# Pool mixer: three norms moved into the expert gathers, bias added earlier, modulation on one engine

**Profiler page.** One profiled execution on the slowest core, in us unless ns is written; L12 is line 12 of the kernel. 1 busy time (PEld: TensorE's weight loads), 2 busy tenths in 40 slices (PEclk: granted clock), 3 DMA queues, 4 the chain that ended last, 5 costly groups with the idle time before them and its releaser, 6 DMA issues.

```text
span 4078.1 us, 54583 instructions
## 1 busy us (share of the span) xinstructions
PE 3548.6 (87%) x21557; PEld 2111.4 (52%) x21557; DVE 2614.5 (64%) x4992; ACT 1009.0 (25%) x2716; POOL 1209.9 (30%) x1196
## 2 busy tenths in 40 slices
PE   7988899799996999777777777679999989989998
PEld 4545565698865544233233232255555444548863
DVE  4855534777756666777677674566666566537765
ACT  1432221444412323333332332320000011520000
POOL 1023310435410333433333333222232320014442
PEclk8989999799988999999999999989999999999999
DMA  4146520000025999999999999711111441012233
GB/s 170 42 171 242 209 104 21 10 3 3 3 78 186 399 414 420 420 420 420 420 420 420 420 420 421 298 42 62 62 60 74 156 158 63 1 42 83 83 124 144
DMA packets 183165, 786.13 MB, mean 193 GB/s; under 512 B 12982, under 2 KB 75713, under 8 KB 107904
## 3 DMA queue, kind: packets, MB, share of 16 engines
q0 software_dynamic: 77264, 549.79, 32.7%
q1 hardware_dynamic: 105072, 230.76, 16.0%
q10 hardware_dynamic: 576, 2.10, 0.1%
HBM read 780.51 MB, written 2.10 MB: 192 GB/s over the span
## 4 chain that ended last, share of the span: by engine, by line
PE 52%; DMA 21%; DVE 11%; ACT 3%; issue 1%; POOL 0%; DVEq 0%; SPq 0%; ACTq 0%; POOLq 0%
PE bank L104 27%; DMA row<-in_experts,idxs 16%; PE bank L3156 7%; PE bank L2482 6%; DMA wring<-in_experts,idxs 4%; PE bank L2439 2%; DVE row L2674 2%; PE bank L987 1%; PE bank L968 1%; PE bank L1712 1%; PE bank L1686 1%; PE bank L1702 1%; DMA wring<-in_ffn_w_down 1%; DVE wring L2674 1%; DVE TT L1035 1%
## 5 line engine op out<-in xcount | busy, mean ns | idle before, releaser
L2482 PE MATMUL bank<-row,dg 128*128 128x512 f32 x1444 | 693.7, 621 | 210.6 <-ACT dg L2581 210.4
L2674 DVE CUSTOM_DVE_ANT_0 row<-row,bank 128x1024 f32<-128x1024 f32 x361 | 440.9, 1221 | 301.8 <-DMA row<-in_experts,idxs 282.1
L2482 PEld LDWEIGHTS bank<-row,dg 128*128 128x128 f32 x1444 | 273.1, 197 | 596.2 <-issue 583.0
L2732 POOL DMA_INDIRECT row<-in_experts,idxs x361 | 345.2, 956 | 623.3 <-PE bank L2482 559.1
L2482 PE MATMUL bank<-wring,dg 128*128 128x512 f32 x604 | 292.8, 618 | 70.7 <-ACT dg L2581 70.6
L104 PE MATMUL bank<-hT,wring 128*128 128x256 f32 (+1 forms) x864 | 284.2, 489 | 3.7 <-ACT sq L782 3.0
L3350 DVE TENSOR_TENSOR pad<-pad,bank 128x256 f32<-128x256 f32 (+2 forms) x396 | 154.1, 413 | 192.1 <-PE bank L104 184.9
L2572 ACT ACTIVATE act<-dots 128x2 f32<-128x2 f32 x256 | 52.0, 203 | 832.9 <-DVE dots L2674 832.9
L2674 DVE CUSTOM_DVE_ANT_0 wring<-wring,bank 128x1024 f32<-128x1024 f32 x151 | 184.4, 1221 | 114.0 <-DMA wring<-in_experts,idxs 106.2
L2482 PEld LDWEIGHTS bank<-wring,dg 128*128 128x128 f32 x604 | 114.8, 197 | 234.0 <-issue 227.0
L104 PEld LDWEIGHTS bank<-hT,wring 128*128 128x128 f32 x864 | 164.5, 191 | 118.8 <-issue 101.8
(11 more groups left out here) (585 smaller groups left out, 6616.2 us busy)
## 6 DMA issues: line engine op xcount, KB each, us to landing
wring<-in_ada_w SPq DMA_DIRECT2D x36, 2048.0 KB, 8.5
wring<-in_ffn_w_down SPq DMA_DIRECT2D x50, 1024.0 KB, 6.5
wring<-in_ffn_w_up SPq DMA_DIRECT2D x44, 1024.0 KB, 7.6
wring<-in_peer_w_query SPq DMA_DIRECT2D x16, 1024.0 KB, 11.4
wring<-in_w_in SPq DMA_DIRECT2D x7, 2048.0 KB, 8.3
wring<-in_attn_w_qkv SPq DMA_DIRECT2D x3, 2048.0 KB, 7.8
row<-in_experts,idxs POOLq DMA_INDIRECT x361, 24.8
wring<-in_ffn_w_down SPq DMA_DIRECT2D x10, 512.0 KB, 4.1
```

The source lines that it names most:

```text
L2482: ins = e.matmul(ks[half], self.dg[u % 4], self.places[self.slot[u]][:, 1024 + half * 512:1536 + half * 512], start=(x == 0), stop=(x == 127))
L2674: e.tensor_tensor_reduce(row, row, P.pairs[g % 2], 1.0, 0.0, MUL, ADD, self.dots[:, g % 2, x:x + 1]).then_inc(*V.up("pg_dot", j))
L2732: e.indirect_dma_start(self.places[r], None, P.i["experts"], bass.IndirectOffsetOnAxis(ap=idu[:, b, j % 128:j % 128 + 1], axis=0)).then_in ...
```

**Starting point.**

| what | value |
|---|---|
| median of 3 runs | 4088.48 us (4077.39 to 4091.12) |
| profiled execution, its own time | 4079.96 us |
| span of its profile | 4078.1 us |
| PE, DVE, ACT, POOL busy | 87%, 64%, 25%, 30% |
| moved by DMA | 786.13 MB, mean 193 GB/s |

**Computes.**

```python
# tail of the first block, per block of 128 tokens
y = sum over 128 experts e of gate_e * gelu(h . down[e]) * up[e]
x = rms_norm(x + gt2 * y, final_norm_g)

# second block, layer 0, for x with (sh1, sc1, g1, ...), for ctx with its own
h = rms_norm(x, norm_w[0, 0]) * (1 + sc1) + sh1
# pool mixer: four channel groups, windows 2, 4, 8, 16
mean = windowed mean of h over the tokens
y = (concat over groups g of (mean - h)[g] @ w[g] + b) * scale
x = x + g1 * y
h2 = rms_norm(x, norm_w[0, 1]) * (1 + sc2) + sh2     # enters the MLP
```

**Patch.**

- Blocks 5, 4 and 3 of the pool mixer (x blocks 3, 2, 1) get their mean square, root, scaling and shift inside the gathers of the last expert block, at steps 77 to 117; the mod rows of x (scale and shift, spread over the partitions by TensorE, kept by ScalarE) are made at steps 60 to 75. Three norms stay in the stage: block 2, and the two of ctx.
- The loads of the band table (2.7 MB) and of the bias are issued behind the last gather. ctx, the pool scale (twice, straight to where the gates are multiplied in) and the group matrices are loaded when the stage begins, and the first loads of the feed-forward weights wait until those have landed.
- x gets gate * scale * bias added beside the banded products, so the bias is no pass of its own behind the output products; the gate rows are read from PSUM without a copy.
- The modulation into h2T runs on ScalarE alone, eight tiles per block in place of four; VectorE does none of it.
- Buffers of the stage are laid out anew, so that they don't touch what the gathers use.

The diff, cut (`...` marks what is left out):

```diff
-        self.n01 = HiddenState(self, 0, 1, True, "pmix", "n01", "pm_x")
+        self.n01 = HiddenState(self, 0, 1, True, "pmix", "n01", "pm_x", alone=True)
...
+    EARLY = {77: 5, 91: 4, 105: 3}
...
+            if g == 3 and x in (64, 72):
+                P.cycle((0, 1))
+                P.pmix.row_pe(pe, 0, x == 72)
...
+            if g == 3 and x in (67, 75):
+                ac.wait_ge(*P.at("pq_sel", 0, 4))
+                P.pmix.row_keep(ac, 0, x == 75)
+            if g == 3 and x in self.EARLY:
+                P.pmix.square(ac, self.EARLY[x])
+            if g == 3 and x - 6 in self.EARLY:
+                P.pmix.root(ac, self.EARLY[x - 6])
...
+            if g == 3 and x == 60:
+                P.pmix.scale_dv(dv, V, 0)
+            if g == 3 and x - 4 in self.EARLY:
+                P.pmix.mean(dv, V, self.EARLY[x - 4])
+            if g == 3 and x - 10 in self.EARLY:
+                P.pmix.normed(dv, V, self.EARLY[x - 10])
+            if g == 3 and x - 12 in self.EARLY:
+                P.pmix.shifted(dv, V, self.EARLY[x - 12])
...
             e.indirect_dma_start(self.places[r], None, P.i["experts"], bass.IndirectOffsetOnAxis(
                 ap=idu[:, b, j % 128:j % 128 + 1], axis=0)).then_inc(*self.L[r].up("pg_row", j))
+        P.pmix.loads(po)
...
-        ac.wait_ge(*P.at(name, "turned", q, 1))
-        for c in range(4, 8):
-            e.activation(P.h2T[:, c, q * 128:(q + 1) * 128], P.ps(name, q, 1)[:, (c - 4) * 128:(c - 3) * 128], ACT.Identity,
-                         scale=self.As[v][:, c:c + 1], bias=m[:, sh + c:sh + c + 1, v]).then_inc(*A.up())
-        A.mark("free", name, q, 1)
+        for half in (0, 1) if self.alone else (1,):
+            ac.wait_ge(*P.at(name, "turned", q, half))
+            for c in range(4 * half, 4 * half + 4):
+                e.activation(P.h2T[:, c, q * 128:(q + 1) * 128], P.ps(name, q, half)[:, c % 4 * 128:c % 4 * 128 + 128], ACT.Identity,
+                             scale=self.As[v][:, c:c + 1], bias=m[:, sh + c:sh + c + 1, v]).then_inc(*A.up())
+            A.mark("free", name, q, half)
...
-    BLOCKS = (2, 3, 4, 5, 0, 1)
+    BLOCKS = (2, 0, 1)
 
     def __init__(self, P):
         super().__init__(P, "pmix", "experts")
-        self.hr = P.h2T.rearrange("p c t -> p (c t)").rearrange("p (b n) -> p b n", b=6)
+        low, ex = P.top, P.experts
+        self.hr = [P.h2T.rearrange("p c t -> p (c t)")[:, n * 1024:n * 1024 + 1024] for n in (1, 2, 0)]
+        self.hr += [P.rout.h2[:, n] for n in (1, 2, 3)]
+        P.top = low + 256
         self.dT = P.mem("dT", 8 * T, 8, T)
+        self.pw = P.mem("pw", 2048, 8, 256)
         self.band = P.mem("band", 4 * BAND, 4, BAND)
...
+    def loads(self, po):
+
+        i, e = self.P.i, po.e
+        e.dma_start(self.band, i["pband"].rearrange("p (g n) -> p g n", g=4)).then_inc(*self.L[0].up("pool_band"))
+        e.dma_start(self.pb, i["pool_b_2"][0].partition_broadcast(128)).then_inc(*self.L[2].up("pool_b"))
 
     def po(self, po):
         super().po(po)
         i, e = self.P.i, po.e
         e.dma_start(self.P.cx, i["ctx_2"][0].rearrange("(b p) n -> p b n", p=128)).then_inc(*self.Lc.up("ctx2"))
-        e.dma_start(self.band, i["pband"].rearrange("p (g n) -> p g n", g=4)).then_inc(*self.L[0].up("pool_band"))
+        for v in range(2):
+            e.dma_start(self.gr[v], i["pool_scale_2"][0].partition_broadcast(128)).then_inc(*self.L[3].up("pool_scale"))
         e.dma_start(self.pw, i["pool_w_2"][0].rearrange("g (a p) n -> p (g a) n", p=128)).then_inc(*self.L[1].up("pool_w"))
-        e.dma_start(self.psc, i["pool_scale_2"][0].partition_broadcast(128)).then_inc(*self.L[3].up("pool_scale"))
-        e.dma_start(self.pb, i["pool_b_2"][0].partition_broadcast(128)).then_inc(*self.L[2].up("pool_b"))
+
+    def scale_dv(self, dv, V, v):
+        P, e = self.P, dv.e
+        e.tensor_scalar(self.As[v], P.modT[1][:, 8:16, v], 1.0, None, ADD).then_inc(*V.up())
+        dv.wait_ge(*V.now())
+        e.tensor_tensor(self.As[v], self.As[v], P.nw2[:, 0:8], MUL).then_inc(*V.up("pm_As", v))
+
+    def mean(self, dv, V, b):
+        st = self.st
+        dv.wait_ge(*self.P.at("pm_sq", b))
+        dv.e.tensor_scalar(st[:, b:b + 1], st[:, b:b + 1], 1.0 / D, 1e-6, MUL, ADD).then_inc(*V.up("pm_mean", b))
+
+    def normed(self, dv, V, b):
+        P, e, st, v = self.P, dv.e, self.st, 1 if b < 2 else 0
+        dv.wait_ge(*P.at("pm_rt", b))
+        e.reciprocal(st[:, 12 + b:13 + b], st[:, 6 + b:7 + b]).then_inc(*V.up())
+        dv.wait_ge(*P.at("pm_sc_row", v))
+        dv.wait_ge(*V.now())
+        e.scalar_tensor_tensor(out=self.hr[b], in0=self.rows(b), scalar=st[:, 12 + b:13 + b], in1=self.Ar[v],
+                               op0=MUL, op1=MUL).then_inc(*V.up("pm_normed", b))
+
+    def shifted(self, dv, V, b):
+        v = 1 if b < 2 else 0
+        dv.wait_ge(*self.P.at("pm_sh_row", v))
+        dv.wait_ge(*self.P.at("pm_normed", b))
+        dv.e.tensor_tensor(self.hr[b], self.hr[b], self.Br[v], ADD).then_inc(*V.up("pm_hr", b))
 
     def dv(self, dv):
         super().dv(dv)
-        P, e, V, st, m = self.P, dv.e, self.V, self.st, self.P.modT[1]
+        P, e, V = self.P, dv.e, self.V
+        self.scale_dv(dv, V, 1)
+        for b in self.BLOCKS:
+            self.mean(dv, V, b)
+            self.normed(dv, V, b)
+            self.shifted(dv, V, b)
+        dv.wait_ge(*P.at("pool_scale"))
         for v in range(2):
-            e.tensor_scalar(self.As[v], m[:, 8:16, v], 1.0, None, ADD).then_inc(*V.up())
-            dv.wait_ge(*V.now())
-            e.tensor_tensor(self.As[v], self.As[v], P.nw2[:, 0:8], MUL).then_inc(*V.up("pm_As", v))
-        for b in self.BLOCKS:
-            v = 1 if b < 2 else 0
-            dv.wait_ge(*P.at("pm_sq", b))
-            e.tensor_scalar(st[:, b:b + 1], st[:, b:b + 1], 1.0 / D, 1e-6, MUL, ADD).then_inc(*V.up("pm_mean", b))
-            dv.wait_ge(*P.at("pm_rt", b))
-            e.reciprocal(st[:, 12 + b:13 + b], st[:, 6 + b:7 + b]).then_inc(*V.up())
-            dv.wait_ge(*P.at("pm_rows", v))
-            dv.wait_ge(*V.now())
-            e.scalar_tensor_tensor(out=self.hr[:, b], in0=self.rows(b), scalar=st[:, 12 + b:13 + b], in1=self.Ar[v],
-                                   op0=MUL, op1=MUL).then_inc(*V.up())
-            dv.wait_ge(*V.now())
-            e.tensor_tensor(self.hr[:, b], self.hr[:, b], self.Br[v], ADD).then_inc(*V.up("pm_hr", b))
-        dv.wait_ge(*P.at("pool_scale"))
-        dv.wait_ge(*P.at("pm_gates"))
+            for n in range(2):
+                cs = slice(n * 512, n * 512 + 512)
+                dv.wait_ge(*P.at(f"pm_gate{v}", n))
+                e.tensor_tensor(self.gr[v][:, cs], self.gr[v][:, cs], P.ps(f"pm_gate{v}", n), MUL).then_inc(*V.up("free", f"pm_gate{v}", n))
+        dv.wait_ge(*P.at("pool_b"))
+        dv.wait_ge(*V.now())
+        bias = self.Ar
         for v in range(2):
-            e.tensor_tensor(self.gr[v], self.gr[v], self.psc, MUL).then_inc(*V.up())
+            e.tensor_tensor(bias[v], self.gr[v], self.pb, MUL).then_inc(*V.up("pm_bias"))
+        P.n01.scales_dv(dv)
         for c in range(8):
             dv.wait_ge(*P.at("pm_d", c))
             e.tensor_copy(self.dT[:, c, 0:NC], P.ps("pm_d0", c)[:, 0:NC]).then_inc(*V.up("free", "pm_d0", c))
-        dv.wait_ge(*P.at("pool_b"))
-        P.n01.scales_dv(dv)
+            if c < 6:
+                dv.wait_ge(*P.at("pm_bias"))
+                e.tensor_tensor(self.rows(c), self.rows(c), bias[1 if c < 2 else 0], ADD).then_inc(*V.up("pm_based", c))
         for b in range(6):
             xb = self.rows(b)
             dv.wait_ge(*P.at("pm_y", b))
+            dv.wait_ge(*P.at("pm_based", b))
             dv.wait_ge(*V.now())
             for half in range(2):
                 cs = slice(half * 512, half * 512 + 512)
-                e.tensor_tensor(self.tmp[:, cs], P.ps("pm_y", b, half), self.pb[:, cs], ADD).then_inc(*V.up("free", "pm_y", b, half))
-            dv.wait_ge(*V.now())
-            e.tensor_tensor(self.tmp, self.tmp, self.gr[1 if b < 2 else 0], MUL).then_inc(*V.up())
+                e.tensor_tensor(self.tmp[:, cs], P.ps("pm_y", b, half), self.gr[1 if b < 2 else 0][:, cs], MUL).then_inc(*V.up("free", "pm_y", b, half))
             dv.wait_ge(*V.now())
             e.tensor_tensor(xb, xb, self.tmp, ADD).then_inc(*V.up("pm_x", 1, b))
-            if b >= 2:
-                P.n01.modulate_dv(dv, b - 2)
             P.n01.rows_dv(dv, b)
-        for b in (4, 5):
-            P.n01.modulate_dv(dv, b)
+
+    def square(self, ac, b):
+        P = self.P
+        if b == 0:
+            ac.wait_ge(*P.at("ctx2"))
+        ac.e.activation(self.hr[b], self.rows(b), ACT.Square, accum_out=self.st[:, b:b + 1]).then_inc(*P.experts.A.up("pm_sq", b) if b > 2 else self.A.up("pm_sq", b))
+
+    def root(self, ac, b):
+        P, st = self.P, self.st
+        ac.wait_ge(*P.at("pm_mean", b))
```

(84 more changed lines are left out.)

**After the run.** Change in run time: -0.39%.

Over 12 runs each, the kernel before took 4083.91 us (median; 4077.39 to 4098.93) and the changed one 4069.26 us (4063.5 to 4093.24). The medians lie 14.7 us apart; the ratio is 0.9961, 95% interval 0.9946 to 0.9975: 10 to 22 us faster. The profiled execution took 4068.61 us, its span 4066.8 us, where that of before was 4078.1 us. These runs of one kernel differ by up to 30 us, and the longest have the lowest clock: of the changed kernel, the run of 4063.5 us had a mean granted clock of 0.955, that of 4093.24 us one of 0.947.

A forecast was written before the change was run, and what follows sets the result against it. No engine is full between the last gathers and the feed-forward stage; one chain of hand-overs sets the end. Norms 9 + bias 7.6 - modulation 4.2 = 12.4 us, from 4088.5 to about 4076 us, 80% range 4064 to 4088.

The forecast's parts named there:

- Norms: Start of the stage up to the banded products: three norms hide in the last gathers, products start near 2648.2, 9 us gained.
- Landing of ctx: Load of ctx at the stage's start: about 6 us instead of 9.3, as feed-forward weights wait behind it, landing near 2640.7.
- Bias: Loop behind the output products: one VectorE pass leaves, each block about 5.05 us instead of 6.3, 7.6 us gained.
- Modulation: ScalarE's eight tiles per block fit inside the loop, but 24 tiles take 8.7 us behind the last root: 4.2 us lost.
- Banded products: Between norms and output products: they take 19.75 us either way, with room on VectorE for the bias additions.
- The other side: End of the experts: band table loads and square roots between Gelus delay it some 16 us, time about 4092 us.

**Why the prediction was right, and in which step it was wrong.**

The forecast was a fall of 12.4 us, from 4088.5 to 4076 us: 9 us from the norms and 7.6 from taking the bias pass out of the loop behind the output products, less 4.2 for the modulation on ScalarE alone. Measured were 4083.91 to 4069.26 us, 14.7 us between the medians, ratio 0.9961 (0.9946 to 0.9975); in the traces the span fell by 11.3 us. The forecast time is 6.7 us too high, and 4.6 us of that is its starting point: 4088.5 was the median of three runs, and twelve gave 4083.9.

**The main cause** is a shorter chain of VectorE and ScalarE between the last expert and the feed-forward stage: from the end of the final norm to the first feed-forward product the profile shows 77.4 us in place of 89.1. Three things pay for it. With the three early norms alone put back into the stage, the stretch of the norms grew from 13.84 to 20.25 us; with the bias pass alone put back behind the products, the stretch of the output products grew from 41.6 to 49.2 us; with the feed-forward weights alone sent at once, beside ctx, the stretch of the norms grew to 17.18 us.

- *Norms: said 9 us, measured 9.34.* The step was that three norms, made early, hide in gathers that the DMA paces at 420 GB/s, and that the landing of ctx then sets the start of the products. Both hold: the last gather landed in 26.01 us (before 26.02), and VectorE idled 3.08 us for ctx. Of the 9.34 us, 6.4 went when the three norms were put back. The other 2.9 stayed with all six norms in the stage: the mod rows of x were ready there, and the first scaling began 1.88 us into the stage and not 5.15. The forecast counted from the landing of ctx and so had both in one number. The landing is part of this gain: with the three norms early but ctx landing after 9.1 us, the stretch was only 6.0 us shorter than before.
- *Landing of ctx: said 6 us, measured 5.7.* With the feed-forward weights sent at once it took 9.1 us. As it took 9.3 us before, with the band table beside it too, moving the band table away was not enough to make it short; holding the weights back as well was what did.
- *Bias: said 7.6 us, measured 7.56* when the bias pass was put back. The step was that one pass of VectorE leaves each of the six blocks, and that the wait for ScalarE's square then stands bare. Both hold: every block went from 6.3 to 5.05 us, in which VectorE is busy 3.57 us and idles 1.22 us for the square.
- *Modulation: said -4.2 us, measured -3.7.* The step was that ScalarE's doubled work fits inside the loop and piles up behind the last block. With the modulation shared by both engines again, and all else as changed, the output stretch took 37.9 us in place of 41.6, and a block the same 5.05 us. The 24 tiles behind the last root ran at 0.35 us each, a little faster than the 0.36 reckoned. The change would be better without this part by the traces; the whole times (ratios 0.9967 and 0.9961) can't tell the two apart.
- *Banded products: said "19.75 us either way", measured 21.16.* This is the step that failed, by 1.4 us: a term put at nothing without a reason. VectorE's bias additions beside the products are not the cause: without them the products took 21.0 us. Nor are the loads beside them: with the DMA at 82 GB/s during the products (92 before) they took 21.0 us too. TensorE is idle ahead of them and starts at half clock (granted clock 0.50, that is 1.2 GHz), and the half clock lasted longer. In the changed kernel it was 0.50 up to 2652.5 and 0.75 in the next 1.5 us, with the first product at 2647.26; before, it was 0.50 up to 2660.0 and 0.83 in the next 1.5 us, with the first product at 2657.38. Taken as a step from 0.50 to 1.00, these shares put the rise about 6.0 and 3.1 us behind the first product. As an estimate from these rows, 2.9 us more at half clock cost half of that, 1.4 us, which is what was measured. With the six norms back, and the products starting 7 us later, the rise came some 2.9 us behind the first product and the products took 19.6 us again, additions and all. The Trainium skill, page "TensorE: Matmul & The Clock Gate", section "Part 1: The HAM clock gate (the "warmup" mystery)", says that the clock is 1.2 GHz after idling and that the moment of the rise depends on where the first matmul falls in an observation that runs freely, not tied to the kernel. The traces agree in that the rise came at different distances from the same first product. The section puts that scatter at ±500 ns; here the distances are some 3 us apart, and the measurement decides. Why a kernel gets the one or the other stays open, and the trace before couldn't tell it.
- *The other side*, that the band table behind the last gather and the square roots between Gelus delay the experts by 16 us, did not happen; only the table's 6.5 us of them had been worked out. The table landed 31.4 us after its issue, so behind the last rows, and the final norm ended at 2633.42 (before 2634.20).

The measured ratio gives 15.9 us (0.39% of 4083.91), the traces 11.3 in the span and 11.8 in this stage. The interval of 10 to 22 us holds both. Ahead of this stage the two traces differ by 0.8 us in sum and behind it by 1.2 us, so it is not shown that the rest is anything but scatter.

**What to carry to other kernels.**

Between two stages where no engine is full, take the chain of hand-overs apart and count only what stands on it: a pass taken off the bounding engine counts once per block, but work that fills a wait (here 1.28 us of tiles while another engine squares) frees nothing when it moves, and piles up behind the last block on the engine that gets it (here 3.7 us). Work whose inputs are ready early belongs into the stage before if that one is paced by the DMA (here 6.4 us). Once the compute ahead of a load is gone, the load is the chain: send it alone and first (here 3.3 us). And a stretch that begins behind an idle TensorE need not keep its length when its start moves (here 1.4 us more).

**What the runs showed that was not expected.**

The same 96 matmul records of the banded products took 19.6 to 19.8 us when they began 20 to 23 us into the stage, and 21.0 to 21.3 us when they began 13.5 to 17.2 us into it, in six traces; the difference lies in how long the granted clock stayed at 0.50 after they had begun: some 2.9 and 3.1 us in the two short ones, 5.6 to 6.2 us in the four long ones, by stretches of 1.5 us. Here an earlier start gave back 1.4 us of what it gained. Between the last matmul of the mod rows and the first banded product TensorE idled 14.63 us before and 6.86 us after, so the shorter idle time had the longer half clock behind it. Over all six traces this idle time was 13.3 and 14.6 us ahead of the two short ones and 6.8 to 10.4 us ahead of the four long ones; six traces don't show whether the idle time is the cause.
